# Attention norm of a four-tile kernel: roots spread and applied by tile instead of by head

## The chip, the cores and the metric

One NeuronCore of one Trainium2 chip runs the whole program. The metric is the device time of one execution in microseconds (us); smaller is better. Its engines work side by side and meet in semaphores: TensorE (PE; PEld is its weight load), VectorE (DVE), ScalarE (ACT), GpSimd (POOL) and SyncE (SP). Data come from HBM through 16 DMA engines, whose work is issued by SP and POOL. SBUF is the on-chip memory of 128 partitions; PSUM, where matmuls write, has eight banks of 512 float32 for each partition.

## The reference, cut to what matters

A backbone of two layers on 512 latent tokens (and 256 context tokens in layer 0), width 1024, all in float32. Layer 0 mixes tokens by a Fourier transform, layer 1 by differential attention; each is followed by an expert retrieval (PEER). The change touches the end of the attention and the start of the retrieval behind it:

```
def finish(o):                        # o: 512 tokens x 8 heads x 128
    o = rmsnorm(o, sub_g) * (1 - lam_init)     # over the 128 values of a head
    return o.reshape(*o.shape[:2], H * 2 * Dh) @ w_out
...
xl = xl + ga1_l * yl
hl = modulate(rmsnorm(xl, norm_g[i, 1]), sh2_l, sc2_l)
xl = xl + ga2_l * peer_ffn(hl...)     # q = h @ w_q; scores with keys; top 16 of 128 x 128 per head;
                                      # 16 experts x 8 heads: gelu(u . h) * gate, times v, summed
return rmsnorm(xl, final_g)
```

## The kernel before, in words

The 512 tokens are four tiles (m = 0 to 3, LT = 4) of 128. After attention the values lie transposed in `QT[:, m, h, :]`: for each tile and each of 8 heads a block of 128 (values of the head, on the partitions) by 128 (tokens). `OT(h)` is head h of all tiles. The norm's factor differs by token and head. `roots` holds it as a column for each (h, m), with tokens on partitions; it has to be spread over all partitions with tokens along the free axis. For that TensorE multiplies a column, broadcast to 128x128, by the identity (line 1000): 32 matmuls, each in two records of the trace, four of one head into one PSUM bank. VectorE then multiplies `OT(h)` by the spread bank and by the gain `subg` (line 1148), eight instructions, of which `t_onorm` counts each.

`attention_out(pe, m, half)` (line 1013) is the output product of one tile and one half (512) of the width: 8 matmuls over the heads, 16 records. It writes `out_ps(m)`: banks 0 and 1 for tile 0, banks 6 and 7 for the others. Its first call waits for the output weights (`wo_in`), for all 8 heads of `t_onorm`, and for the last use of the banks by the modulation rows (`m1_late_read`). `attention_finish(dve, m)` waits for both halves (`t_y`), multiplies by the gate (line 1154) and adds to X (line 1156).

The order around it is written out by hand in `second_layer()`. TensorE: attention, tile 0's two halves, tile 1's first half, `turn_h(0)` (the modulated h of tile 0 transposed into banks 4 and 5, line 1413), the query product of head 0 (bank 2, line 1268), `q_turn` (line 1275), `key_product` (bank 3, line 1285), tile 1's second half, then query, turn and keys of head 1, then the units. VectorE: attention, finish of tile 0, norm of tile 0 (lines 1400 to 1405), `route_first(0)` (top 16 and expert numbers of head 0, lines 1309 to 1382), finish of tile 1, keys of head 1 (lines 1309 to 1324), then the units. ScalarE squares and copies between them (lines 1394, 1418, 1292, 1297).

A unit is one head of one tile: 16 experts for each token. POOL gathers one row of 1 MB at a time (128 tokens x 2048 float32, line 1643) into a ring of eight slots; VectorE forms the dot product (line 1560), ScalarE the gelu and a diagonal matrix (lines 1516 to 1527), TensorE accumulates (line 1479, four records) and so frees the slot. There are 32 units, 512 gathers. The product halves of tile 2 stand in unit 0 and those of tile 3 in unit 1 (`OUT_HALVES`), with `attention_finish` of both in unit 1.

SP loads the keys and the query weights of head 2 when the attention's sums are there, those of head 3 after `t_onorm` 8, and those of heads 4 to 7 after `t_y` 4; POOL loads those of heads 0 and 1 and then begins the gathers.

Of the kernel before, what the change touches and what calls it, by code (L numbers as in the profile page):

```python
# [14 lines left out]
P = 128  # L15
D = 1024
# [98 lines left out]
def build(nc, x, cc, w_mod0, w_early1, w_late1, b_mod, norm_g, cols, four_w, diff_w_in, diff_lam, diff_g, diff_w_out, peer_wq,  # L115
# [39 lines left out]
    def sem(name):  # L155
        if name not in sems:
            sems[name] = nc.alloc_semaphore(name)
        return sems[name]

    def wait(eng, name, value):  # L160

        if not (isinstance(value, int) and value <= 0):
            eng.wait_ge(sem(name), value)
# [748 lines left out]
    def attention_pe(pe):  # L912
        for i in range(N_FIRST, len(STEPS)):
            step_product(pe, i)
            if i == N_FIRST + 1:
                token_turn(pe, 5, xn_last, xn_last_ps)
            if i > N_FIRST and STEPS[i - 1][0] < 8:
                step_turn(pe, i - 1)
            for j in range(IN_STEPS - 1):
                if late_ready(j) + 1 == i - N_FIRST:  # L920
                    late_spread(pe, 1, j)

        def scores(i):

            h, m = UNITS[i]
            wait(pe, "t_exp", i - 1)
            for c, lo, hi in ((0, 0, 4), (1, 0, 2), (1, 2, 6), (0, 4, 6)):
                if (c, lo) == (0, 4):
                    pe.wait_ge(sem("t_shared"), i + 1)
                last = nc.tensor.matmul(by_tile(score_ps(i)[:, c * K + lo * P:c * K + hi * P]),  # L930
                                        QT[64 * c:64 * c + 64, m, h, :], KT[64 * c:64 * c + 64, lo:hi, h, :],
                                        start=True, stop=True)
                if (c, lo) == (1, 0):
                    last.then_inc(sem("t_shared"), 1)
            last.then_inc(sem("t_scores"), 1)

        def turn(i, r):
            if r == 0:
                pe.wait_ge(sem("t_diff"), i + 1)
            wait(pe, "t_turn_out", 2 * i + r)  # L940
            for k in range(HALF):
                last = nc.tensor.transpose(turn_ps[:, k * P:(k + 1) * P],  # L942
                                           prob(i)[:, 2, (HALF * r + k) * P:(HALF * r + k + 1) * P], ident_sb)
            last.then_inc(sem("t_turn"), 1)

        def mix(h, first, end):

            if first == 0:
                pe.wait_ge(sem("t_turn_out"), 2 * LT * (h + 1))
                wait(pe, "t_oT", h)  # L950
                if h == 0:
                    pe.wait_ge(sem("m1_late_read"), IN_STEPS + 1)
            for k in range(first, end):
                mm = nc.tensor.matmul(o_ps, v_of(k)[:, h * P:(h + 1) * P], probT(h)[:, k, :],  # L954
                                      start=(k == 0), stop=(k == NT - 1))
            if end == NT:
                mm.then_inc(sem("t_mix"), 1)

        def square_sum(h):

            pe.wait_ge(sem("t_sq"), h + 1)
            for m in range(LT):
                last = nc.tensor.matmul(bank(0)[:, LT * h + m:LT * h + m + 1], SQ(h)[:, m, :], late_ones(1)[:, 0:1],
                                        start=True, stop=True)
            if h == HEADS - 1:
                last.then_inc(sem("t_sum"), 1)

        pe.wait_ge(sem("p_turn_out"), turned(len(STEPS)))
        pe.wait_ge(sem("p_read"), len(STEPS))
        pe.wait_ge(sem("m1_late_read"), IN_STEPS - 1)  # L970
        for i in range(2):
            scores(i)
        late_spread(pe, 1, IN_STEPS - 1)
        for i, (h, m) in enumerate(UNITS):
            if i + 2 < len(UNITS):
                scores(i + 2)
            turn(i, 0)
            if h > 0:
                mix(h - 1, MIX_PARTS[m], MIX_PARTS[m + 1])
            if i == len(UNITS) - 1:  # L980
                square_sum(2)
                square_sum(3)
            turn(i, 1)
            if i == 2:
                late_spread(pe, 1, IN_STEPS)
            if i >= len(UNITS) - 2:
                square_sum(4 * (i - len(UNITS) + 2))
                square_sum(4 * (i - len(UNITS) + 2) + 1)
        mix(HEADS - 1, 0, NT)
        late_spread(pe, 1, LATE - 2)  # L990
        late_spread(pe, 1, LATE - 1)

        square_sum(HEADS - 2)
        square_sum(HEADS - 1)

        pe.wait_ge(sem("t_root"), 2)
        for h in range(HEADS):
            wait(pe, "t_onorm", h - 3)
            for m in range(LT):
                last = nc.tensor.matmul(bank(4 + h % 4)[:, m * P:(m + 1) * P],  # L1000
                                        roots[:, LT * h + m:LT * h + m + 1].to_broadcast([P, P]), ident_sb,
                                        start=True, stop=True)
            last.then_inc(sem("t_spread"), 1)

    def attention_out(pe, m, half):
        if (m, half) == (0, 0):
            pe.wait_ge(sem("wo_in"), 48)
            pe.wait_ge(sem("t_onorm"), HEADS)
            pe.wait_ge(sem("m1_late_read"), LATE)
        if m >= 2 and half == 0:  # L1010
            pe.wait_ge(sem("t_y_out"), m)
        for h in range(HEADS):
            last = nc.tensor.matmul(out_ps(m)[:, half * 512:(half + 1) * 512], QT[:, m, h, :],  # L1013
                                    wo(h)[:, half * 512:(half + 1) * 512],
                                    start=(h == 0), stop=(h == HEADS - 1))
        if half:
            last.then_inc(sem("t_y"), 1)
# [60 lines left out]
    def attention_dve(dve):  # L1078
# [64 lines left out]
        dve.wait_ge(sem("t_orms"), 1)  # L1143
        nc.vector.reciprocal(roots, roots).then_inc(sem("t_root"), 1)
        dve.wait_ge(sem("t_oT"), HEADS)
        for h in range(HEADS):
            dve.wait_ge(sem("t_spread"), h + 1)
            nc.vector.scalar_tensor_tensor(out=OT(h), in0=OT(h), scalar=subg, in1=by_tile(bank(4 + h % 4)),
                                           op0=ALU.mult, op1=ALU.mult).then_inc(sem("t_onorm"), 1)

    def attention_finish(dve, m):

# [7 lines left out]
    def peer(layer, order):  # L1160
# [571 lines left out]
        def second_layer():  # L1732
            with nc.Block() as block:
                @block.sync
                def _(sp):
                    attention_sp(sp)
                    sp.wait_ge(sem("t_sum"), 1)
                    sp.dma_start(keys, keys_t[1]).then_inc(S("keys"), 16)
                    load_wq(sp, 2)
                    sp.wait_ge(sem("t_onorm"), HEADS)  # L1740
                    load_wq(sp, 3)
                    sp.wait_ge(sem("t_y"), LT)
                    for h in range(4, 8):
                        load_wq(sp, h)
                    sp.dma_start(at(LAST_G_AT, D), final_g.to_broadcast([P, D])).then_inc(sem("final_g_in"), 16)
                    for t in range(LT):
                        sp.wait_ge(sem("l_done"), t + 1)
                        sp.dma_start(out[t * P:(t + 1) * P, :], y_of(t)).then_inc(sem("stored"), 16)
                    sp.wait_ge(sem("stored"), 16 * LT)
# [9 lines left out]
                @block.tensor  # L1759
                def _(pe):  # L1760
                    attention_pe(pe)
                    attention_out(pe, 0, 0)
                    attention_out(pe, 0, 1)
                    attention_out(pe, 1, 0)
                    turn_h(pe, 0)
                    q_product(pe, 0)
                    q_turn(pe, 0)
                    W(pe, "keys", 16)
                    key_product(pe, 0)
                    attention_out(pe, 1, 1)  # L1770
                    q_product(pe, 1)
                    q_turn(pe, 1)
                    key_product(pe, 1)
                    for u in range(units):
                        pe_unit(pe, u)
# [15 lines left out]
                @block.vector  # L1791
                def _(dve):
                    attention_dve(dve)
                    attention_finish(dve, 0)
                    norm_dve(dve, 0)
                    route_first(dve, 0)
                    attention_finish(dve, 1)
                    first_keys(dve, 1)
                    last_keys(dve, 1)
                    for u in range(units):  # L1800
                        dve_unit(dve, u)
                    finish_tile(dve, tiles - 1)
                    last_dve(dve, tiles - 1)
# [77 lines left out]
```

## Time and profile before

| | |
|---|---|
| runs | 3873.38, 3878.23, 3879.23 us, median 3878.23 |
| the profiled execution | 3875.79 us; its span 3874.0 us, mean granted clock of TensorE 0.978 |
| TensorE (PE) busy | 3383.3 us (87%) |
| VectorE busy | 2696.3 us (70%) |
| ScalarE busy | 1646.8 us (43%) |
| GpSimd busy | 1448.6 us (37%) |
| DMA queue of the gathers | 1375.82 MB, 86.5% of the 16 engines' span |
| line 1000 (spread) | 64 records, 2486.8 to 2496.4 |
| line 1148 (application) | 8 instructions, 2489.0 to 2496.8 |
| line 1013 (output product) | 128 records, 2497.6 to 2625.5 |

The span runs from the first to the last instruction of the profiled execution, and all times of rows count from its start. The busy shares are averages over stages of different kind. The passage between the attention and the second retrieval lies from about 2486 to 2546; the retrieval then runs to the end. The granted clock is 1.00 where TensorE has its full 2.4 GHz and 0.50 at 1.2 GHz.

### The profile page before, as it was taken

Reading aid. Unit: us, or ns where it says so; the run is one execution under the profiler, and the core shown is the slowest. Engines: PE = TensorE matmul, PEld = TensorE weight load, DVE = VectorE, ACT = ScalarE, POOL = GpSimd, SP = SyncE. Lnnn points to the kernel's source line nnn. Section 1 sums busy time; section 2 is a strip of 40 time slices with the busy share of each in tenths; the row PEclk is TensorE's granted clock in tenths of the full one; section 3 lists DMA queues with packets and bytes.
Section 4 is the critical chain, followed back from the end, with each engine's and each line's share of the span. In section 5 each row is a group of like instructions: output and inputs, shape, how many; then the busy total and the mean of one; then the engine's idle time right before and its main releaser. Section 6 shows DMA issues by size and latency. Waiting matters only on the chain. (4 is left out here: it accounts for less than half of the span.)

```text
span 3874.0 us, 36853 instructions
## 1 busy us (share of the span) xinstructions
PE 3383.3 (87%) x9536; PEld 1669.6 (43%) x9536; DVE 2696.3 (70%) x6318; ACT 1646.8 (43%) x4788; POOL 1448.6 (37%) x1321
## 2 busy tenths in 40 slices
PE   8988888889988988999998898998888888888886
PEld 4433433334444544455554574543333333433332
DVE  5767777767989988555555578466777777767765
ACT  3134444444555544533343316334445444444443
POOL 0044444444444444444444300033434444444442
PEclk9999999999999999999999999999999999999999
DMA  7389999999999999999999971279999999999998
GB/s 311 141 351 420 420 419 416 414 420 392 419 398 409 406 419 419 404 419 420 419 418 419 382 276 55 87 306 413 420 420 416 420 413 414 406 420 417 413 413 331
DMA packets 202772, 1462.17 MB, mean 377 GB/s; under 512 B 23104, under 2 KB 23488, under 8 KB 27328
## 3 DMA queue, kind: packets, MB, share of 16 engines
q0 software_dynamic: 189648, 1375.82, 86.5%
q1 hardware_dynamic: 12912, 84.00, 5.5%
q8 instruction: 76, 1.25, 0.1%
q14 instruction: 136, 1.11, 0.1%
HBM read 1457.63 MB, written 2.10 MB: 377 GB/s over the span
## 5 line engine op out<-in xcount | busy, mean ns | idle before, releaser
L1479 PE MATMUL ps<-arena 128*128 128x512 f32 x5048 | 2402.4, 615 | 426.5 <-ACT arena L1527 422.8
L1643 POOL DMA_INDIRECT arena<-experts,arena x1280 | 1428.7, 1116 | 2038.2 <-PE ps L1479 1756.6
L1560 DVE CUSTOM_DVE_ANT_0 arena<-arena 128x1024 f32<-128x1024 f32 x1280 | 1559.3, 1225 | 844.1 <-DMA arena<-experts,arena 835.3
L1479 PEld LDWEIGHTS ps<-arena 128*128 128x128 f32 x5048 | 918.4, 193 | 1728.9 <-ACT arena L1527 878.3
L1516 ACT ACTIVATE arena<-arena 128x1 f32<-128x1 f32 x1280 | 258.1, 202 | 1558.6 <-DVE arena L1560 1548.6
L1527 ACT ACTIVATE arena<-arena 128x128 f32<-128x128 f32 x1262 | 506.8, 402 | 104.1 <-PE ps L1479 15.6
L1520 ACT ACTIVATE arena<-arena 128x1 f32<-128x1 f32 x1280 | 377.1, 295 | 91.0 <-issue 3.8
L1268 PE MATMUL ps<-arena 128*128 128x256 f32 x1280 | 289.6, 379 | 2.2 <-ACT arena L1418 2.2
L1268 PEld LDWEIGHTS ps<-arena 128*128 128x128 f32 x1280 | 241.9, 190 | 62.0 <-issue 30.4
L717 PE MATMUL ps<-arena 128*128 128x256 f32 x1024 | 233.4, 381 | 4.5 <-PEq L1649 4.5
L717 PEld LDWEIGHTS ps<-arena 128*128 128x128 f32 x1024 | 195.1, 192 | 53.0 <-issue 29.2
L1516 ACT ACT_TABLE_LOAD x91 | 116.8, 1283 | 6.6
L1560 DVE DVE_READ_ACCUMULATOR2_ANT arena<- 128x1 f32 x1280 | 105.0, 82 | 0.0
L1301 ACT ACT_TABLE_LOAD x80 | 102.6, 1283 | 1.4
L563 PE MATMUL ps<-arena 128*128 128x512 f32 x192 | 83.3, 593 | 1.0 <-ACT arena L381 1.0
L235 DVE SCALAR_TENSOR_TENSOR arena<-arena 128x512 f32<-128x512 f32 x112 | 79.1, 748 | 4.2 <-issue 0.5
L216 POOL DMA_DIRECT2D arena<-w_late x16 | 8.6, 535 | 172.0 <-DVE arena L266 141.8
L1098 DVE TENSOR_REDUCE arena<-ps 128x2 f32<-128x1536 f32 x32 | 56.2, 1757 | 18.3 <-PE ps L930 17.0
L930 PE MATMUL ps<-arena 64*128 64x512 f32 (+1 forms) x256 | 64.1, 552 | 3.0 <-ACTq L1036 2.5
L1366 DVE TENSOR_TENSOR arena<-arena 128x256 f32<-128x256 f32 x160 | 61.1, 423 | 7.4
L1285 PEld LDWEIGHTS ps<-arena 128*128 128x128 f32 x320 | 48.5, 193 | 39.8 <-issue 38.4
L1292 ACT COPY arena<-ps 128x256 f32<-128x256 f32 x80 | 28.9, 361 | 83.1 <-PE ps L1268 83.0
(179 smaller groups left out, 2053.4 us busy)
## 6 DMA issues: line engine op xcount, KB each, us to landing
arena<-diff_w_in SPq DMA_DIRECT2D x24, 1024.0 KB, 7.9
arena<-experts,arena POOLq DMA_INDIRECT x1280
arena<-w_mod SPq DMA_DIRECT2D x16, 1024.0 KB, 5.0
arena<-w_late POOLq DMA_DIRECT2D x16, 1024.0 KB, 5.3
arena<-peer_wq SPq DMA_DIRECT2D x12, 1024.0 KB, 9.4
arena<-w_mod SPq DMA_DIRECT2D x4, 2048.0 KB, 18.2
arena<-w_early SPq DMA_DIRECT2D x8, 1024.0 KB, 9.3
arena<-b_mod POOLq DMA_DIRECT2D x12, 512.0 KB, 10.3
```

The source lines that it names most:

```text
L235: last = nc.vector.scalar_tensor_tensor(out=a, in0=w[:, k, :], scalar=c, in1=a, op0=ALU.mult, op1=ALU.add)
L563: last = nc.tensor.matmul(f_out_ps(i)[:, half * 512:(half + 1) * 512], YT[:, k, t * P:(t + 1) * P], f_wout[:, k, half * 512:(half + 1) * 512],
L717: last = nc.tensor.matmul(bank(2 + i % 2, 256), a_tokens(t)[:, k, :], w[:, k, :], start=(k == 0), stop=(k == KD - 1))
L930: last = nc.tensor.matmul(by_tile(score_ps(i)[:, c * K + lo * P:c * K + hi * P]), QT[64 * c:64 * c + 64, m, h, :], KT[64 * c:64 * c + 64, ...
L1268: last = nc.tensor.matmul(q_ps, hT[:, k, :], wq[head][:, k, :], start=(k == 0), stop=(k == KD - 1))
L1301: nc.scalar.activation(expo, shifted, ACT.Exp, accum_out=total)
L1479: last = nc.tensor.matmul(acc(t)[:, half * 512:(half + 1) * 512], diag[:, placed(n) % DIAGS, :], ring[:, n % SLOTS, D + half * 512:D + (ha ...
L1516: nc.scalar.activation(act_out[:, j:j + 1], dots[:, j:j + 1], ACT.Gelu)
L1520: weight = nc.scalar.activation(act_out[:, j:j + 1], act_out[:, j:j + 1], ACT.Copy, scale=gate_sb[:, u % AHEAD_UNITS, j:j + 1])
L1527: nc.scalar.activation(diag[:, placed(n) % DIAGS, :], pid, ACT.Copy, scale=act_out[:, j:j + 1]).then_inc(S("diag"), 1)
L1560: nc.vector.tensor_tensor_reduce(out=u_row, in0=u_row, in1=h_of(t), scale=1.0, scalar=0.0, op0=ALU.mult, op1=ALU.add, accum_out=dots[:, j: ...
L1643: nc.gpsimd.indirect_dma_start(out=ring[:, n % SLOTS, :], out_offset=None, in_=experts, in_offset=bass.IndirectOffsetOnAxis(ap=idx_sb[:, u ...
```

## The change

The roots are spread and applied by tile, each tile into two banks: tile 0 into 4 and 5, tile 1 into 6 and 7, tile 2 into 2 and 3, tile 3 into 6 and 7. One VectorE instruction of 128x1024 applies a tile. Only tile 0's stand in front of its output product. Tiles 1 and 2 are spread behind tile 0's product and applied behind the norm of tile 0; the query product of head 0 waits for the application of tile 2. Tile 3 is spread behind the key product of head 0 and applied behind `route_first`. The first half of tile 1's product moves from ahead of `turn_h` to behind the spread of tile 3 and waits for all four applications. SP's load of the weights of head 3 waits for all four too.

```diff
-        for h in range(HEADS):
-            wait(pe, "t_onorm", h - 3)
-            for m in range(LT):
-                last = nc.tensor.matmul(bank(4 + h % 4)[:, m * P:(m + 1) * P],
-                                        roots[:, LT * h + m:LT * h + m + 1].to_broadcast([P, P]), ident_sb,
-                                        start=True, stop=True)
-            last.then_inc(sem("t_spread"), 1)
+        root_spread(pe, 0)
+
+    SPREAD_BANK = (4, 6, 2, 6)
+
+    def spread_ps(m):
+
+        return PS[:, SPREAD_BANK[m] * 512:SPREAD_BANK[m] * 512 + D]
+
+    def root_spread(pe, m):
+        if m == 2:
+            pe.wait_ge(sem("m1_late_read"), LATE)
+        if m == 3:
+            pe.wait_ge(sem("t_onorm"), 2)
+        for h in range(HEADS):
+            last = nc.tensor.matmul(spread_ps(m)[:, h * P:(h + 1) * P],
+                                    roots[:, LT * h + m:LT * h + m + 1].to_broadcast([P, P]), ident_sb,
+                                    start=True, stop=True)
+        last.then_inc(sem("t_spread"), 1)
+
+    def out_norm(dve, m):
+        dve.wait_ge(sem("t_spread"), m + 1)
+        nc.vector.scalar_tensor_tensor(out=QT[:, m, :, :], in0=QT[:, m, :, :], scalar=subg,
+                                       in1=by_tile(spread_ps(m)), op0=ALU.mult, op1=ALU.mult
+                                       ).then_inc(sem("t_onorm"), 1)
 
     def attention_out(pe, m, half):
         if (m, half) == (0, 0):
             pe.wait_ge(sem("wo_in"), 48)
-            pe.wait_ge(sem("t_onorm"), HEADS)
             pe.wait_ge(sem("m1_late_read"), LATE)
+        if half == 0:
+            pe.wait_ge(sem("t_onorm"), LT if m == 1 else m + 1)
...
-        for h in range(HEADS):
-            dve.wait_ge(sem("t_spread"), h + 1)
-            nc.vector.scalar_tensor_tensor(out=OT(h), in0=OT(h), scalar=subg, in1=by_tile(bank(4 + h % 4)),
-                                           op0=ALU.mult, op1=ALU.mult).then_inc(sem("t_onorm"), 1)
+        out_norm(dve, 0)
...
-                    sp.wait_ge(sem("t_onorm"), HEADS)
+                    sp.wait_ge(sem("t_onorm"), LT)
                     load_wq(sp, 3)
...
                     attention_out(pe, 0, 0)
                     attention_out(pe, 0, 1)
-                    attention_out(pe, 1, 0)
+                    root_spread(pe, 1)
+                    root_spread(pe, 2)
                     turn_h(pe, 0)
+                    pe.wait_ge(sem("t_onorm"), 3)
                     q_product(pe, 0)
                     q_turn(pe, 0)
                     W(pe, "keys", 16)
                     key_product(pe, 0)
+                    root_spread(pe, 3)
+                    attention_out(pe, 1, 0)
                     attention_out(pe, 1, 1)
...
                     norm_dve(dve, 0)
+                    out_norm(dve, 1)
+                    out_norm(dve, 2)
                     route_first(dve, 0)
+                    out_norm(dve, 3)
                     attention_finish(dve, 1)
```

## Rows read from the trace of the kernel before

**Rows 1.** Chain of waits in order of time, 2486 to 2540: start, us, what.

```profile
2486.82 9.94 PE ps L1000 x64
...
2497.65 13.99 PE ps L1013 x32
2511.66 1.23 DVE arena L1154
...
2518.66 1.10 PE ps L1413 x8
...
2520.86 3.73 PE ps L1268 x16
...
2526.75 0.30 DVE arena L1309
...
2537.12 1.22 DVE arena L1154
...
2539.75 0.30 DVE arena L1309
```

**Rows 2.** The same chain, further pieces of units 0 and 1.

```profile
2566.83 1.72 PE ps L1479 x4
...
2619.24 6.87 PE ps L1013 x16
```

**Rows 3.** Windows: length, busy PE, PEld, DVE, ACT, POOL (instructions), PEclk, DMA share, GB/s.

```profile
2550.00:2600.00 50.00, 50.00 (x138) 25.35 (x137) 36.56 (x87) 20.86 (x66) 20.55 (x18) 1.00 1.00 405
2700.00:2750.00 50.00, 44.03 (x113) 20.38 (x112) 37.74 (x88) 22.33 (x71) 21.39 (x21) 0.97 1.01 419
```

**Rows 4.** Timeline of POOL: start, us, what, idle before and releaser. Gathers 0, 8, 28.

```profile
2536.92 0.99 POOL L1643 DMA_INDIRECT arena<-experts,arena  x1 [49.76 <-DVE arena L1375]
...
2549.26 0.94 POOL L1643 DMA_INDIRECT arena<-experts,arena  x1 [2.09 <-PE ps L1479]
...
2612.43 0.94 POOL L1643 DMA_INDIRECT arena<-experts,arena  x1 [7.42 <-PE ps L1479]
```

**Rows 5.** Timeline of VectorE: dot products of rows 0, 9, 17, 27, 28.

```profile
2542.67 1.21 DVE L1560 CUSTOM_DVE_ANT_0 arena<-arena 128x1024 f32<-128x1024 f32 x1
...
2566.87 1.23 DVE L1560 CUSTOM_DVE_ANT_0 arena<-arena 128x1024 f32<-128x1024 f32 x1 [0.49 <-DMA arena<-experts,arena]
...
2586.82 1.23 DVE L1560 CUSTOM_DVE_ANT_0 arena<-arena 128x1024 f32<-128x1024 f32 x1 [1.26 <-DMA arena<-experts,arena]
...
2612.98 1.22 DVE L1560 CUSTOM_DVE_ANT_0 arena<-arena 128x1024 f32<-128x1024 f32 x1 [1.25 <-DMA arena<-experts,arena]
2617.95 1.22 DVE L1560 CUSTOM_DVE_ANT_0 arena<-arena 128x1024 f32<-128x1024 f32 x1 [3.73 <-DMA arena<-experts,arena]
```

**Rows 6.** Timeline of VectorE, application by head: the second waits for 16 records.

```profile
2490.64 0.75 DVE L1148 SCALAR_TENSOR_TENSOR arena<-arena,ps 128x512 f32<-128x512 f32 x1 [0.88 <-PE ps L1000]
```

**Rows 7.** Timeline of VectorE, the norm's instruction of 128x1024.

```profile
2516.02 1.28 DVE L1402 SCALAR_TENSOR_TENSOR arena<-arena 128x1024 f32<-128x1024 f32 x1
```

**Rows 8.** Timeline of SP, and line 910: the output weights.

```profile
2481.17 0.33 SPq L910 DMA_DIRECT2D arena<-diff_w_out  x1
...
DMA to landing us min/median/max: 10.0/10.0/10.0
```

**Rows 9.** Windows, columns as in rows 3: clock, and pace of small records.

```profile
2485.00:2486.00 1.00, 0.81 (x6) 0.72 (x5) 0.56 (x3) 0.00 (x0) 0.00 (x0) 0.67 0.97 418
2492.00:2496.00 4.00, 4.00 (x37) 4.00 (x37) 3.08 (x5) 0.00 (x0) 0.00 (x0) 0.98 1.01 422
2540.00:2541.00 1.00, 0.00 (x0) 0.00 (x0) 0.93 (x8) 0.00 (x0) 0.69 (x2) 0.50 1.01 426
2550.00:2551.00 1.00, 1.00 (x3) 0.38 (x2) 0.77 (x2) 0.20 (x1) 0.20 (x1) 0.91 0.95 401
2648.00:2650.00 2.00, 0.00 (x0) 0.00 (x0) 1.38 (x3) 0.20 (x1) 0.94 (x1) 1.00 1.01 406
```

**Rows 10.** Timeline of TensorE: its first expert row behind the passage.

```profile
2545.23 1.19 PE L1479 MATMUL ps<-arena 128*128 128x512 f32 x1 [6.12 <-ACT arena L1527]
```

## The prediction

> **What bounds the kernel now.** The only stage that the change touches is the passage from the attention to the second layer of expert retrieval, some 60 us of 3874. I read it first in the chain of waits in order of time [rows 1]. It runs through the 64 spreading matmuls of line 1000, three halves of the output product (line 1013, 6.9 us each), the attention residual and norm on VectorE, the turn of h (L1413), the query product (L1268) and the routing of head 0 on VectorE (2526.75 to 2537.03). From there it does not go to the gathers but stays on VectorE: residual of tile 1 (L1154 at 2537.12), keys of head 1 (from 2539.75), and then TensorE's first expert row at 2545.23 [rows 10]. Behind that the chain is TensorE alone, piece against piece, from 2545.23 to past 2626 [rows 2]: sixteen rows of a unit cost 1.72 us each, and the four halves of the output product of tiles 2 and 3 that stand in units 0 and 1 add 27.5 us.
>
> The windows say when the bound changes. From 2550 to 2600 TensorE is busy 50.00 of 50 us, and from 2700 on the DMA share is 1.01 [rows 3]. So the last retrieval layer is bound by TensorE at its head and by the gathers afterwards. The join can be seen in the gathers (numbered from 0): gather 28 is issued at 2612.43 after 7.42 us of waiting for TensorE [rows 4], and its row is used at 2617.95, 4.97 us behind row 27, where the queue's own pace is 2.49 us (rows 9 and 17 are used at 2566.87 and 2586.82) [rows 5]. Up to gather 28 the transfers follow TensorE; what is later on TensorE at its first expert row is later at gather 28, and from there all transfers follow.
>
> **The change, part by part.** Let X be the shift of TensorE's first expert row, now at 2545.23.
>
> Spreading tile 0 alone. All is unchanged up to 2486.82, when the roots are there. The first 16 records (heads 0 and 1 now, tile 0 then: 8 matmuls of the same shape, two records each) release VectorE at 2490.64 [rows 6]. Then one scalar_tensor_tensor of 128x1024 stands where eight of 128x512 stood: 1.28 us by the one row of that shape [rows 7]. The product can start at 2490.64 + 1.28 + 0.11 = 2492.03 instead of 2497.65: -5.6. It also waits for the output weights. They are issued at 2481.17 and take 10.0 us [rows 8], so they land at about 2491.2 to 2491.5: a cover of 0.5 us, free if nothing slips, and each us of slip costs one.
>
> Spreading tiles 1 and 2 stands on TensorE behind the two halves of tile 0 in place of a half of tile 1. At full clock 37 such records start in 4 us [rows 9], so 32 take 3.5 us; VectorE and ScalarE need 7.0 us from the end of tile 0's product (2511.66) to the turn of h (2518.66) [rows 1]. It is hidden, with 3.5 us of idling left over.
>
> Roots on tiles 1 and 2: two instructions of 1.28 us on VectorE behind the norm; TensorE now waits for both before the query product, as the spread of tile 2 lies in the banks of that product. Turn and copy take 2520.86 - 2518.66 = 2.2 us, two instructions with their gap and wait 2.8: +0.6.
>
> Spread of tile 3: 16 records, 1.7 us, behind the key product and hidden by the routing on VectorE. But its application stands behind route_first on VectorE, and both halves of tile 1 wait for it, since that spread lies in the banks that they write. Now one half is done before the turn and the other runs beside the routing. With the change it is, from the end of the routing (R): 0.1 + 1.28 + 0.1 for the application; 13.7 for two halves; then query product, turns and key product of head 1, which are queued behind them, 5.9 by those of head 0 (2520.86 to 2526.75 [rows 1]); then the keys on VectorE, 2.92 us (2539.75 to 2542.67 [rows 1, 5]). Together 24.0 us from R to the first dot product, where now it is 2542.67 - 2537.03 = 5.6. So +18.4, which I carry as 18.3. The residual of tile 1 hides beside the query product of head 1. VectorE has all its later work queued behind this wait, and ScalarE and TensorE wait for VectorE's first dot product.
>
> Sum without the clock: -5.6 + 0.6 + 18.3 = **+13.3 us**.
>
> Clock. The granted clock was 0.50 (the lower level, 1.2 GHz) from 2485.3 to 2492.1, and so in the whole stretch in which the first 16 records run; it came back 5.3 us after the spreads had restarted TensorE, and after the 6.12 us of idling that ended at 2545.23 it came back 4.9 us behind the restart (2550.1) [rows 9, 10]. (a) The first half of the product now begins at 2492.03 after a pause of some 1.5 us. Bounds: 0, if the clock rises at 2492.1 all the same, to 2.45 (half of 4.9 us, in which half of the work is done). I take 1.7, nearer to the upper end, since the clock is low already when the pause comes. (b) TensorE idles 3.5 to 3.7 us before the turn of h. Two us without any matmul, 2648 to 2650, went by at a clock of 1.00; the 6.12 us cost it [rows 9, 10]. Bounds 0 and 3.4 (the query product's 3.7 us wholly at half speed); I take 1.5, between the two: the pause is shorter than the one that cost the clock and nearly twice as long as the one that did not. (c) Before the two halves of tile 1 TensorE idles 10 us, more than the 6.12, so the clock is low and comes back 4.9 us in: 2.4, at most 2.7 (half of 5.3), at least 1.7 if it comes back earlier as in (a). The idle time before the first expert row, 5.6 us, is there in both kernels, with the same loss. Together +5.6, bounds 1.7 and 8.6.
>
> The Trainium skill ("TensorE: Matmul & The Clock Gate", Part 1: The HAM clock gate) holds that the slow clock is the default state and activity releases it. By that rule (the low clock from 2540 on in this trace agrees) (c) is sure; a kernel costed at the full clock throughout would come to 13.3, rival 1. The rule speaks against the change, which puts three more pauses on TensorE.
>
> What DMAs move: the weights of head 3 go from an idle queue at 2497.5 to the end of the new application, near 2537, beside the gathers (1024 KB, 2.5 us). SP's last four weight loads wait for the end of tile 3's product as before and shift with it. POOL's queue is not touched: it starts its gathers 13.3 - 18.3 + 3.2 = about 1.8 us earlier, issues eight and stops at the ring's end; 20 us of transfers and the 2.5 us are done near 2560, before the first slot comes free at about 2568. So the load is hidden; without that cover it costs 2.5.
>
> X = 13.3 + 1.7 + 1.5 + 2.4 = **18.9 us**. Nothing gives it back: TensorE had no idle time from 2545.23 to gather 28, the gathers had none to spare behind it. Against the profiled execution (span 3874.0, time 3875.8) that is 3894.7; it lay 2.4 below the median 3878.2, which gives **3897**.
>
> **Rivals.**
> 1. The clock costs nothing beyond today's: +13.3, 3891.5. For it: the pauses are short in (a) and (b). Against it: (c). Chance 0.2.
> 2. TensorE catches up: the stage behind row 0 is bound by the transfers after all. Then only the DMA's idle time counts. Row 8 now lands at 2564.4 (2.49 ahead of row 9); then it is issued at 2549.26 + 18.9 = 2568.2 and takes the 5.5 us that gather 28 took alone: 2573.7, +9.3, 3887.5. Against it: the chain without a hole [rows 2]. Chance 0.1.
> 3. Faster: the gathers start earlier (5.0 us without clock losses, 1.8 with them), and the ring of eight rows, 8 x 2.49 = 20 us, covers VectorE's stall, so that the end follows the start of the gathers: 3873 to 3876. It decides at the reuse of slot 0: it would have to come free within 20 us of the first gather. Now that takes 12.3 us (2536.92 to 2549.26 [rows 4]); with 18.3 + 2.4 more it is 33. Chance 0.05.
> 4. Tile 1's product is not really behind the routing (the wait is met earlier than I read it), and the effects cancel: within 0.2%. Chance 0.05.
>
> **How the numbers follow.** The forecast (0.6) is +18.9; with rivals 1 and 2 it holds 0.9. The clock's bounds give 15.0 to 21.9 (3893 to 3900), rival 1 3891.5, rival 2 3887.5, and medians of runs that lie between 3873.38 and 3879.23 can differ by 2 us by themselves. The range is 3887 to 3902. A measurement of this kernel tells about 0.2% (7.8 us) from no change. Slower by more: 0.89; within it: 0.07; faster: 0.04.
>
> **What would show it.** Line 1013's first matmul near 2492; VectorE's first residual near 2506 to 2508; the query product within 3.5 us of the turn of h; line 1013 idle for some 10 us ahead of tile 1, released by VectorE's application; a VectorE wait of some 16 us for line 1013 behind the routing; the first expert row 14 to 20 us later than now; a hole in the DMA share near 2560. Wrong would be: an expert row near 2545, or a later stretch up to gather 28 in which TensorE is less full than now, so that the end moves less than the first row. A low granted clock in (a) or (b) for longer than taken would bring more.

## The result, and the profile after

The change makes the kernel slower by half a percent: 3892.66 us (median of 7 runs, 3891.22 to 3897.78) against 3878.23 (7 runs, 3870.43 to 3880.85). The ratio is 1.0051, with a 95% interval of 1.0041 to 1.0060. The forecast was 3897, in a range of 3887 to 3902.

| | before | after |
|---|---|---|
| profiled execution, span (us) | 3874.0 | 3896.0 |
| TensorE busy | 3383.3 | 3387.3 |
| VectorE busy | 2696.3 | 2694.8 |
| roots ready (start of the first spread) | 2486.82 | 2488.71 |
| from there to tile 0's product | 10.83 | 5.33 |
| to TensorE's first expert row | 58.41 | 79.00 |
| to the issue of gather 28 | 125.6 | 146.3 |
| to the last dot product | 1372.8 | 1392.9 |

No engine has more to do: TensorE runs 9536 matmul records in both, and its busy time is 4.0 us longer with a lower granted clock in places shown below. All times below are read from the moment the roots are ready, since the stage ahead of it is not touched and ended 1.9 us later in this execution. In the code after, line 1011 is the spread (1000 before), 1018 its application (1148), 1031 the output product (1013), 1169 the gated residual (1154), 1428 the turn of h (1413), 1283 the query product (1268), 1324 the keys (1309) and 1494 the expert rows (1479).

The chain of waits of the kernel after, in order of time (start, us, what), answers to [rows 1] and [rows 10]:

```profile
2488.71 3.80 PE ps L1011 x16
2492.62 1.29 DVE arena L1018
2493.91 0.14 issue
2494.04 15.84 PE ps L1031 x32
2509.91 1.22 DVE arena L1169
...
2516.96 2.48 DVE arena L1018 x2
2519.48 6.49 PE ps L1283 x16
...
2528.13 0.30 DVE arena L1324
...
2538.50 1.29 DVE arena L1018
2539.84 16.84 PE ps L1031 x32
2556.67 3.47 PE ps L1283 x16
...
2562.23 0.30 DVE arena L1324
...
2567.71 6.24 PE ps L1494 x8
```

Tile 0's product starts 5.5 us sooner after the roots. But the chain now runs through the product twice: the second time all 32 records of tile 1 stand between the routing and the first expert row, together with query product, turn and keys of head 1, where before only the residual and the keys stood. The timeline shows TensorE's pause ahead of the turn and the two long waits (start, us, what, in brackets the idle time before and who ended it):

```profile
2516.92 1.09 PE L1428 MATMUL ps<-arena 128*128 128x128 f32 x8 [3.48 <-DVE arena L1420]
...
2539.84 16.84 PE L1031 MATMUL ps<-arena 128*128 128x512 f32 x32 [9.95 <-DVE arena L1018]
...
2556.71 1.23 DVE L1169 TENSOR_TENSOR arena<-ps,arena 128x1024 f32<-128x1024 f32 x1 [16.93 <-PE ps L1031]
```

TensorE stands for 9.95 us until VectorE has applied tile 3; then VectorE stands for 16.93 us until TensorE has multiplied tile 1. Each waits for the other in turn, work that before ran side by side. The windows of after (columns as in [rows 3]):

```profile
2517.00:2518.00 1.00, 1.00 (x8) 0.77 (x8) 1.00 (x1) 0.00 (x0) 0.00 (x0) 1.00 0.00 0
2519.00:2520.00 1.00, 0.52 (x1) 0.50 (x2) 0.43 (x1) 0.06 (x1) 0.00 (x0) 0.50 0.00 0
2524.00:2525.00 1.00, 1.00 (x4) 0.82 (x3) 0.00 (x0) 0.00 (x0) 0.00 (x0) 0.50 0.00 0
...
2545.00:2546.00 1.00, 1.00 (x3) 0.53 (x2) 0.00 (x0) 0.00 (x0) 0.69 (x2) 0.71 0.98 418
...
2564.00:2572.00 8.00, 4.29 (x5) 1.85 (x6) 7.54 (x22) 2.77 (x10) 0.26 (x1) 0.63 0.01 3
```

The clock is at 0.50 for most of the query product and for the first 5.7 us of tile 1's product. In the last line the DMA engines stand at 0.01 for 8 us: eight rows lie in the ring, and no slot comes free. POOL's timeline has the wait, gather 8 issued 83.0 us behind the roots (62.4 before) and 33.4 us behind gather 0:

```profile
2538.30 0.99 POOL L1658 DMA_INDIRECT arena<-experts,arena  x1 [49.25 <-DVE arena L1390]
...
2571.74 0.94 POOL L1658 DMA_INDIRECT arena<-experts,arena  x1 [23.73 <-PE ps L1494]
```

Gather 28 and the last dot product of after, and the last one of before:

```profile
2635.01 0.94 POOL L1658 DMA_INDIRECT arena<-experts,arena  x1 [7.63 <-PE ps L1494]
```

```profile
3881.61 1.22 DVE L1575 CUSTOM_DVE_ANT_0 arena<-arena 128x1024 f32<-128x1024 f32 x1 [1.24 <-DMA arena<-experts,arena]
```

```profile
3859.61 1.23 DVE L1560 CUSTOM_DVE_ANT_0 arena<-arena 128x1024 f32<-128x1024 f32 x1 [1.26 <-DMA arena<-experts,arena]
```

The first expert row is 20.6 us later, gather 28 20.7 (7.63 us of waiting for TensorE ahead of it, 7.42 in [rows 4]), and the last dot product 20.1. The loss is made in 80 us and kept for 1300.

### The profile page after: what moved, and what is told of

Same layout as the page of the kernel before. It is cut to its first block and busy times, and to the rows that moved or that the text cites. A ratio compares the mean times of both kernels' runs of the same rounds, so it can differ in the third digit from the quotient of the medians.

```text
span 3896.0 us, 36851 instructions
## 1 busy us (share of the span) xinstructions
PE 3387.3 (87%) x9536; PEld 1672.7 (43%) x9536; DVE 2694.8 (69%) x6314; ACT 1646.1 (42%) x4788; POOL 1456.8 (37%) x1321
## 5 line engine op out<-in xcount | busy, mean ns | idle before, releaser
L1494 PE MATMUL ps<-arena 128*128 128x512 f32 x5048 | 2399.7, 615 | 431.2 <-ACT arena L1542 427.5
L1494 PEld LDWEIGHTS ps<-arena 128*128 128x128 f32 x5048 | 918.7, 193 | 1728.6 <-ACT arena L1542 881.3
L1283 PEld LDWEIGHTS ps<-arena 128*128 128x128 f32 x1280 | 244.5, 192 | 63.1 <-issue 30.9
L717 PEld LDWEIGHTS ps<-arena 128*128 128x128 f32 x1024 | 196.0, 193 | 52.7 <-issue 29.3
L1531 ACT ACT_TABLE_LOAD x91 | 116.8, 1283 | 6.6
L1316 ACT ACT_TABLE_LOAD x80 | 102.6, 1283 | 1.4
L563 PE MATMUL ps<-arena 128*128 128x512 f32 x192 | 83.3, 593 | 0.9 <-ACT arena L381 0.9
L1031 PE MATMUL ps<-arena 128*128 128x512 f32 x128 | 60.8, 634 | 11.5 <-DVE arena L1018 11.5
```

Source lines behind the costliest of these rows:

```text
L717: last = nc.tensor.matmul(bank(2 + i % 2, 256), a_tokens(t)[:, k, :], w[:, k, :], start=(k == 0), stop=(k == KD - 1))
L1283: last = nc.tensor.matmul(q_ps, hT[:, k, :], wq[head][:, k, :], start=(k == 0), stop=(k == KD - 1))
L1316: nc.scalar.activation(expo, shifted, ACT.Exp, accum_out=total)
L1494: last = nc.tensor.matmul(acc(t)[:, half * 512:(half + 1) * 512], diag[:, placed(n) % DIAGS, :], ring[:, n % SLOTS, D + half * 512:D + (ha ...
L1531: nc.scalar.activation(act_out[:, j:j + 1], dots[:, j:j + 1], ACT.Gelu)
```

## The experiments

All numbers in one table; the three middle columns come from one profiled execution each and count from the roots; the change of the median and the ratio are against the kernel before in the same series of runs.

| kernel | first expert row | gather 28 | last dot product | median | ratio (95% interval) |
|---|---|---|---|---|---|
| before | 58.4 | 125.6 | 1372.8 | | |
| after | 79.0 | 146.3 | 1392.9 | +14.4 | 1.0051 (1.0041, 1.0060) |
| after, again (e0) | 78.6 | 145.9 | 1391.1 | +22.7 | 1.0052 (1.0038, 1.0065) |
| tile 3 ahead of routing (e1) | 64.1 | 130.3 | 1376.3 | +2.2 | 1.0008 (0.9998, 1.0017) |
| pauses filled (e2) | 72.7 | 139.2 | 1387.0 | +14.6 | 1.0038 (1.0024, 1.0051) |
| before, row 0 delayed (e3) | 73.7 | 138.2 | 1383.6 | +14.5 | 1.0035 (1.0022, 1.0049) |
| two spreads in front (e4) | 54.4 | 121.5 | 1367.0 | -3.4 | 0.9991 (0.9982, 1.0000) |
| the same, product early (e5) | 56.7 | 119.1 | 1365.4 | -3.8 | 0.9985 (0.9976, 0.9994) |
| before, product early (e6) | 59.2 | 122.4 | 1369.0 | -0.2 | 0.9992 (0.9983, 1.0001) |
| before, last pause filled (e7) | 57.5 | 123.7 | 1370.7 | +0.1 | 0.9997 (0.9987, 1.0006) |

One thing must be known to compare the middle columns. The granted clock is at 0.50 for some us about the start of the spreads, and where that stretch lies differs between executions (it began 1.5 us ahead of the roots in before, 1.1 us behind them in e4): the same 64 spreading records took 9.94 us in before, 9.86 in e3, 9.98 in e6 and 9.04 in e7; the same 32 took 5.46 in e4 and 6.39 in e5; the same 16 took 3.80 in after and 2.75 in e2. A difference of 1 us in these columns is not by itself the edit's.

**Tile 3 ahead of the routing (e1).** Against the kernel after:

```diff
-    SPREAD_BANK = (4, 6, 2, 6)
+    SPREAD_BANK = (4, 6, 2, 0)
...
         if m == 3:
-            pe.wait_ge(sem("t_onorm"), 2)
+            pe.wait_ge(sem("t_y_out"), 1)
...
-            pe.wait_ge(sem("t_onorm"), LT if m == 1 else m + 1)
+            pe.wait_ge(sem("t_onorm"), m + 1)
...
                     root_spread(pe, 2)
+                    root_spread(pe, 3)
                     turn_h(pe, 0)
...
-                    root_spread(pe, 3)
                     attention_out(pe, 1, 0)
...
                     out_norm(dve, 2)
+                    out_norm(dve, 3)
                     route_first(dve, 0)
-                    out_norm(dve, 3)
```

> The changed kernel with one part undone: tile 3's roots are spread into banks 0 and 1 (free after the first residual's product) right behind those of tile 2, and applied ahead of the routing, so tile 1's output product no longer waits for the routing on VectorE. All work is kept. Theory (the product of tile 1 waits for VectorE's routing and holds back the first expert row, and that shift reaches the end whole): from the end of the reciprocal of the roots to TensorE's first expert row it takes 58.4 us before and 79.0 after; here the two halves start behind the key product of head 0, some 28 us ahead of the row, so 79.0 - 14.6 = 64.4 us, and 61.6 if the shorter pause before the turn of h keeps the clock. Time: before + 3 to + 6 us. Rival (the loss lies in the clock and in the moved spreads, not in that wait): 76 us or more and before + 15 or more.

Measured: 64.1 us to the first expert row, and the time within the noise of before (+2.2 us; the interval of the ratio is -0.8 to +6.6 us, and 3 to 6 were expected). Its chain of waits:

```profile
2521.32 6.47 PE ps L1283 x16
...
2529.23 0.68 PE ps L1300 x4
2529.92 13.74 PE ps L1031 x32
...
2554.70 5.11 PE ps L1494 x8
```

Tile 1's product starts right behind the key product, without a pause and at full clock. The wait for the routing cost 14.9 of the 20.6 us, the low clock behind it included (the product took 16.84 us in after, 13.74 here: 3.1 us); the rival asked for 76 or more. The query product took 6.47 us here too, so the smaller pause ahead of the turn did not keep the clock, and the branch with 61.6 us fell.

**Pauses filled (e2).** Against the kernel after, with matmuls of no use in three places:

```diff
+    def filler(count, place):
+        for _ in range(count):
+            nc.tensor.matmul(bank(place), ident_sb, X[:, 3, 0:512], start=True, stop=True)
...
                     attention_pe(pe)
+                    filler(1, 6)
...
                     root_spread(pe, 2)
+                    filler(3, 4)
...
                     root_spread(pe, 3)
+                    filler(10, 4)
```

> The changed kernel with matmuls of no use (128x512, 0.86 us each at full clock, result not read) in three pauses of TensorE: one behind the spread of tile 0, three ahead of the turn of h, ten ahead of tile 1's product. Nothing else is changed. Theory (these three pauses cost the clock): tile 0's product takes 14.0 us instead of 15.8, the query product of head 0 3.7 instead of 6.5, tile 1's product 13.9 instead of 16.8; the first expert row comes 71.5 us behind the reciprocal instead of 79.0, and the end is 7.5 us earlier than in the changed kernel, before + 11 to + 14. Rival (the longer times are the price of the new order, or the clock does not answer to such work): 79 us, and the time of the changed kernel.

Measured: 72.7 us to the first row, 6.3 less than after. The chain, and tile 0's product in the timeline:

```profile
2514.43 5.42 PE ps L1287 x16
...
2533.72 14.00 PE ps L1035 x32
```

```profile
2490.81 1.55 PE L1035 MATMUL ps<-arena 128*128 128x512 f32 x3 [0.26 <-DMA arena<-diff_w_out]
```

Both products of the output took 14.0 us (15.8 and 16.8 in after), so their excess was the clock, and it was gone with work in the pauses ahead of them. The query product came down only to 5.4, because the clock fell again at 2514.6, just as that product began, although the pause ahead of the turn had been filled down to 0.90 us; why is open. Of the 6.3 us, 5.7 belong to the three places (1.8, 1.1 and 2.8); 0.6 are a higher clock in the spread of tile 0, which stands ahead of the first filler: there the low stretch began 1.5 us behind the roots in e2 and 1.2 us ahead of them in after. So at tile 0's product the share of the filler is not cleanly told apart; at tile 1's it is. Here another bound was reached: tile 0's product was released by the output weights, 0.3 us behind the filler. In the kernel after they landed (2483.22 + 10.0) 0.8 us ahead of their use. At the end the time is 14.6 above before, where the other two series of after stand at 14.4 and 22.7. The medians do not tell e2 from after; the ratios (1.0038 against 1.0051) point the right way, and their intervals overlap.

**Row 0 delayed (e3).** Against the kernel before, with the `filler` of e2:

```diff
                     q_turn(pe, 1)
                     key_product(pe, 1)
+                    filler(25, 4)
                     for u in range(units):
                         pe_unit(pe, u)
```

> The kernel before with 25 matmuls of no use (21.4 us) on TensorE behind the key product of head 1, ahead of the first expert row. They fill its pause and delay the row by 15.5 us; as the clock then stays up, the first two rows take 3.4 us instead of 6.1, so that TensorE's chain is 12.9 us late. Nothing is moved. Theory (the stage behind is bound by TensorE up to gather 28, then by the gathers): the end comes 12.9 us later. Rival (the transfers are the bound from the start and only their idle time counts): gather 8 would be issued at 2563 and land at 2568.6 instead of 2564.4, and the end be 4.2 us later.

Measured, in its chain and in POOL's timeline:

```profile
2542.22 21.46 PE ps L1007 x50
2563.68 3.43 PE ps L1483 x8
```

```profile
2628.18 0.94 POOL L1647 DMA_INDIRECT arena<-experts,arena  x1 [7.65 <-PE ps L1483]
```

The first row is 15.3 us late, the first two rows take 3.43 us (the kernel after, behind a pause, needs 6.24), and gather 28 is 12.6 us late. The end: 10.8 us in the profile, +0.35% (8.5 to 19 us) in the runs. A delay on TensorE alone, with nothing of the change in it, reaches the end nearly whole; 4.2 us, what the rival gives, lies below the interval.

**Two spreads in front (e4).** Against the kernel after:

```diff
         root_spread(pe, 0)
+        root_spread(pe, 1)
...
-    SPREAD_BANK = (4, 6, 2, 6)
+    SPREAD_BANK = (4, 6, 0, 4)
...
         if m == 2:
-            pe.wait_ge(sem("m1_late_read"), LATE)
+            pe.wait_ge(sem("t_y_out"), 1)
         if m == 3:
-            pe.wait_ge(sem("t_onorm"), 2)
+            pe.wait_ge(sem("e1_hT_out"), 1)
...
-            pe.wait_ge(sem("t_onorm"), LT if m == 1 else m + 1)
+            pe.wait_ge(sem("t_onorm"), m + 1)
...
         out_norm(dve, 0)
+        out_norm(dve, 1)
...
                     attention_out(pe, 0, 1)
-                    root_spread(pe, 1)
-                    root_spread(pe, 2)
+                    attention_out(pe, 1, 0)
                     turn_h(pe, 0)
-                    pe.wait_ge(sem("t_onorm"), 3)
+                    root_spread(pe, 2)
                     q_product(pe, 0)
...
                     root_spread(pe, 3)
-                    attention_out(pe, 1, 0)
                     attention_out(pe, 1, 1)
...
                     norm_dve(dve, 0)
-                    out_norm(dve, 1)
                     out_norm(dve, 2)
                     route_first(dve, 0)
-                    out_norm(dve, 3)
```

and in VectorE's part of the units

```diff
+                if layer and (u, b) == (0, 3):
+                    out_norm(dve, 3)
```

> Application by tile with the old place of tile 1's product. Tiles 0 and 1 are spread in front and applied while TensorE multiplies; tile 2 is spread into banks 0 and 1 between the turn of h and the query product, tile 3 into banks 4 and 5 behind the key product of head 0, and applied on VectorE in unit 0. Tile 1's first half stands ahead of the turn of h again, its second beside the routing. Theory (the front part of the change is worth its 4 to 5 us, and only the wait behind the routing loses them): tile 0's product starts 6.3 to 6.7 us behind the reciprocal instead of 10.8, the clock comes back during the second spread, the spread of tile 2 costs 0.7 us, the first expert row comes 54.9 us behind the reciprocal instead of 58.4, and the time is before - 3.5 us. Rival (a gain in front is taken up by the next wait, or the application in unit 0 delays TensorE there): before, or up to 3 us more.

Measured, in its chain:

```profile
2483.55 5.46 PE ps L1012 x32
2489.01 13.75 PE ps L1032 x32
...
2512.67 3.47 PE ps L1285 x16
...
2537.96 6.00 PE ps L1496 x8
```

Tile 0's product starts 5.46 us behind the roots without a gap, at full clock (13.75 us); the query product has its 3.47 us. The first row comes after 54.4 us, the time is 3.4 us below before, ratio 0.9991 with an upper end of 1.0000: faster by a hair, if at all. In the profile the gain of the front part is kept, 4.0 us at the first row; about 0.9 of them are the place of the low stretch in this execution (e5, with the same front, took 6.39 us where this took 5.46). So the front of the change is worth 3 to 4 us, and what the change paid for it with is mainly the old place of tile 1's product.

**Product of tile 2 early (e5, e6) and the last pause filled (e7).** e6 is the kernel before with this edit, e5 the version with two spreads with the same; e7 is the kernel before with `filler(6, 4)` in the place of e3's 25.

```diff
-        OUT_HALVES = {(0, 4): (2, 0), (0, 11): (2, 1), (1, 3): (3, 0), (1, 8): (3, 1)}
+        OUT_HALVES = {(0, 11): (2, 1), (1, 3): (3, 0), (1, 8): (3, 1)}
...
                     key_product(pe, 1)
+                    attention_out(pe, 2, 0)
                     for u in range(units):
```

> The version with two spreads in front, and in addition the first half of tile 2's output product moved from unit 0 into TensorE's pause ahead of the first expert row. Theory (up to gather 28 TensorE is the bound, so work taken out of that stretch counts): the first expert row comes up to 1.4 us later than in the version with two spreads, unit 0 is 6.9 us shorter, and the clock stays up for the first rows; TensorE alone would gain 7 to 8 us at gather 28. The transfers stood idle for some 6 us in that stretch of the kernel before, and no more can be gained: before - 3.5 - 6, about - 9 us. Rival (the transfers are the bound from the start): no more than before - 3.5.

> The kernel before with that one move alone: the first half of tile 2's output product ahead of the first expert row instead of in unit 0. Theory (TensorE is the bound up to gather 28): first expert row 0.8 us later, 59.2 us behind the reciprocal, gather 28 earlier by 6 to 8 us, the end by 5 to 6. Rival (transfers bound from the start): the end 0 to 1 us later.

> The kernel before with six matmuls of no use (5.1 us) in TensorE's pause ahead of the first expert row. It keeps the row's place and tells what of the move in the other kernel is the clock's: with the clock up, the first two rows could take 3.4 us instead of 6.1, but the second waits for its transfer in this kernel, so the query product of unit 0 starts 1.0 us earlier and the end comes 1 us earlier. Rival (the clock's cost is the full 2.4 us): 2.4 to 2.7 us earlier.

Measured: at gather 28 e6 is 3.2 us ahead of before, where 6 to 8 were expected, e5 6.5 ahead (2.4 ahead of e4), and e7 1.9. In the runs only e5 is clear of 1 (0.9985, which is 2 to 9 us); e6 and e7 are not to be told from before. At the last dot product of the profiles e5 is 7.4 us ahead where 9 were expected, e6 3.8 where 5 to 6 were; both lie between theory and rival, and the intervals of the runs are too wide to choose. The chains of e6 and, in the second fence, of e5 say where the rest went:

```profile
2546.18 13.64 DMA arena<-experts,arena
2559.84 1.23 DVE arena L1560
...
2566.49 8.83 PE ps L1479 x16
```

```profile
2557.91 14.11 DMA arena<-experts,arena
```

In before the chain behind the first row was TensorE's alone [rows 2]. With half a product less in unit 0 transfers become the bound, until about 2560 in e6 and 2572 in e5. The windows say how little the transfers had to give. The first line is before, the second e6, each up to gather 28 (columns as in [rows 3]):

```profile
2545.00:2612.00 67.00, 66.77 (x171) 32.66 (x172) 48.84 (x114) 27.48 (x83) 25.25 (x22) 0.96 1.00 406
...
2549.00:2612.00 63.00, 59.90 (x155) 29.17 (x154) 47.99 (x112) 27.61 (x83) 24.94 (x21) 0.97 1.01 420
```

In before TensorE was full and the DMA engines were all but full too, idle only for about 2.5 us around gather 28 (2611.5 to 2614); the 6 us of idle transfers that e5's expectation counted on were not there. In e6 the DMA engines are full and TensorE idles 3.1 of 63 us. So "bound by TensorE" held for a delay of 15 to 20 us and, with the gathers left where they are, for the first 3 us of a gain, not for 7: in the other direction the next bound lay close behind.

In e7 the granted clock stays at 1.00 over the first rows, and the second row waits for its transfer, as expected. Of its 1.9 us at gather 28, 0.9 are there already at the end of the 64 spreads (9.04 us for 9.94), ahead of the edit. The stretch from the first row to the query product of unit 0, which the edit touches, takes 5.09 us for 6.13: 1.0 us, its theory and not its rival's 2.4. The runs alone decide nothing.

**The changed kernel again (e0).**

> The changed kernel, for a comparison on the same chip and for the spread of its profile. Theory: 79 us from the reciprocal to the first expert row, within 2 us for the clock; before + 14 to + 20 at the end. Rival: none; it measures how far one profile speaks for the others.

Measured: 78.6 us, ratio 1.0052. The two profiles agree within 0.4 us at the first row and 1.8 at the end, while the changes of the median are 14.4 and 22.7: medians of a few runs differ by more than the profiles do, and the recorded ratios (1.0051 and 1.0052) differ less.

## Why the prediction was right

By its own steps, with what the profile after shows:

| step | predicted | measured |
|---|---|---|
| roots to tile 0's product | -5.6 | -5.5 |
| (a) tile 0's product at low clock | +1.7 | +1.85 (15.84 for 13.99) |
| end of product to turn of h | 0 | 0.0 (7.01 for 7.00) |
| turn to query product | +0.6 | +0.4 (2.56 for 2.20) |
| (b) query product to keys | +1.5 | +2.8 (8.65 for 5.89) |
| routing | 0 | 0.0 (10.37 both) |
| end of routing to first dot product, with (c) | +18.3 + 2.4 | +21.1 (26.65 for 5.55), of it (c) 3.1 |
| X | +18.9 | +20.6 |

**The mechanism** is shown, not only argued: e1 takes the wait for the routing away and the first row comes 14.9 us sooner, as worked out (14.6); e3 puts a delay of 15.3 us into the kernel before and gets the same kind of loss.

**The clock** cost 7.7 us in all where 5.6 were forecast, within the bounds of 1.7 to 8.6. (a) was sized rightly. (c) was not quite: tile 1's product took 16.84 us in after and 13.74 at full clock in e1, so 3.1 us, above the 2.4 taken and above the 2.7 that was called the most, because the clock came back 5.7 us into the product and not 4.9 to 5.3. It shows only in part in the row of the table, because the query product of head 1 took 3.47 us where 3.73 had been counted, and the application and its waits 1.34 for 1.48. e2 took (a) and nearly all of (c) away.

The term that was most too small is (b): the clock stayed low for nearly the whole query product, close to the upper bound of 3.4 and not midway. That it would depend on the pause alone is not borne out either: the fall came in e1 with a pause half as long (1.70 us for 3.48), and in e2 with the pause filled. Nor did it fall in that pause: in after it was still 1.00 in the turn behind it (window 2517 to 2518 above) and fell at 2518.3, in a second pause of 1.47 us that the change puts between the turn and the query product, in which TensorE waits for the two applications. In e1 it fell in that pause too, and in e2 right behind it. What took the clock is not settled; in before the same place has a pause of 1.10 us and in e4 none, and it stayed at 1.00. But those two also have half an output product ahead of the turn, where after, e1 and e2 have the many small records of the spreads, and no run separates the two differences.

**Covers**: the spreads of tiles 1 and 2 and the load of head 3's weights cost nothing that can be seen; the output weights had 0.8 us to spare, more than the 0.5 worked out. Gather 0 was issued 49.6 us behind the roots where before it was 50.1, so 0.5 us earlier and not 1.8, as (b) stands ahead of it.

The Trainium skill ("TensorE: Matmul & The Clock Gate", Part 1: The HAM clock gate) holds that the slow clock is the default and that activity releases it. This agrees with (a) and (c), where pauses of 1.5 and 10 us stood ahead and the clock was up in e2 with matmuls in them, but it did not suffice to tell (b), where the clock fell in e2 all the same. With all three pauses filled the first row came 5.7 us sooner by these terms.

**The transfer to the end**: 20.6 us at the first row, 20.7 at gather 28, 20.1 at the last dot product. Rival 2 (only the idle DMA time counts, +9.3) and rival 3 (faster) fall with that: slot 0 came free 33.4 us behind the first gather, as worked out (33), and not within the 20 that rival 3 needed. Rival 1 (+13.3) falls with the three low stretches, and rival 4 (the product not really behind the routing) with the waits of 9.95 and 16.93 us. The forecast of 3897 is 4.3 above the median of 3892.66, though the profiled X came out 1.7 above the forecast. The two misses point in opposite ways, and that the number came out near owes something to this. The medians of the two series (+14.4 and +22.7) lie on either side of +18.9, and the ratios give 16 to 23 us, so I put the difference down to the scatter of medians and to no term of the sum; no run shows more than that.

## What to carry to other kernels

When work is split to let its first part go early, look where the last part's wait ends up: here a buffer choice (tile 3's spread in the banks that tile 1's product writes, with its application behind the routing) put 13.7 us of matmuls behind 10 us of routing that had covered half of them. The same split with every product left in its place kept the gain in the profile (3 to 4 us at the first row); in the time it is at the edge of what the runs can tell. And a stage that is bound by one engine may pass a delay on whole but give back only a part of a gain, until the next bound is met; ask for both directions.

## What the hardware showed that was not expected

The granted clock fell at a place where the engine's pause had been filled with matmuls (e2: 0.79 in the window from 2514 to 2515, then 0.50 to 2518), and in e1 behind pauses of 1.70 us and, after the eight records of the turn, 1.47 us (0.53 in the window from 2520 to 2521), while in the kernel before a window of 2 us without any matmul went by at 1.00 [rows 9]. So the length of the pause just ahead does not tell whether the clock falls. Gather 28, issued when the DMA engines had just run empty (share 0.04 in before, 0.24 and then 0.00 in after), took 5.5 us from issue to use in before and in after alike (2635.01 to 2640.50 in after), where gathers close together follow each other by 2.49.
